# First input product of a hybrid decoder trunk: seven of fourteen column groups with 512-column head matmuls, their banks added up by VectorE

## What was changed

The gate and value groups (q = 0 to 3) and the z groups 11 to 13 take the up-product's form: for each bank and unit two k at a time, two head matmuls of 512 columns and two tail matmuls of 256. xbc and z group 10 keep their three matmuls of 256. In the seven wide groups VectorE reads every bank first, with a `tensor_reduce` that adds the bank's halves into SG, CP or ZX. ScalarE's sigmoid and silu then work in place in SBUF, and the values are multiplied by the gates from SBUF. `halves_summed(q, c)` stands at the head of VectorE's pass q, behind `read_y`; for q = 13 it stands after the loop, before `group_gate(3)`.

```
+WIDE_GROUPS = (*GLU_GATES, *GLU_VALUES, 11, 12, 13)
...
 ACT, pass q, bank c
+                    if q in GLU_GATES or q in WIDE_GROUPS and q in Z_GROUPS:
+                        act.wait_ge(bank_read, s.tile + 4 * q + c + 1)
+                    elif q not in GLU_VALUES:
                         act.wait_ge(cols_done, e * 4 + c - 3)
-                        act.activation(SG[:, c, :], bank[c][:, 0:SEQ], ACT.Sigmoid).then_inc(bank_read, 1)
+                        act.activation(SG[:, c, :], SG[:, c, :], ACT.Sigmoid).then_inc(gate_done, 1)
...
+                            z = ZX[:, 4 * (q - 10) + c, 0:SEQ]
+                            act.activation(z, z, ACT.Silu).then_inc(z_done, 1)
...
 DVE
             def group_gate(g):
-                dve.wait_ge(bank_read, SPANS["in0"].tile + 4 * (Z_GROUPS[g] + 1))
+                if g:
+                    dve.wait_ge(z_done, 4 * g)
...
+            def halves_summed(q, c):
+                dst = (SG[:, c, :] if q in GLU_GATES else
+                       CP[:, 4 * (q // 2) + c, CONF_TAPS - 1:CONF_TAPS - 1 + SEQ] if q in GLU_VALUES else
+                       ZX[:, 4 * (q - 10) + c, 0:SEQ])
+                dve.wait_ge(cols_done, (s.unit + 4 * (q + 1)) * 4 + c - 3)
+                if q in GLU_GATES and q:
+                    dve.wait_ge(value_done, 4 * (q // 2))
+                if q == 11:
+                    dve.wait_ge(conf_dve, CONF_OPS)
+                dve.tensor_reduce(dst, bank[c][:, :].rearrange("p (a t) -> p t a", a=2), AXX, ALU.add).then_inc(bank_read, 1)
...
                 if 0 < g <= GROUPS:
                     read_y(2 * g - 1)
+                if q in WIDE_GROUPS:
+                    for c in range(4):
+                        halves_summed(q, c)
                 if q in GLU_VALUES:
                     for c in range(4):
-                        dve.tensor_tensor(CP[:, j, CONF_TAPS - 1:CONF_TAPS - 1 + SEQ], bank[c][:, 0:SEQ], SG[:, c, :],
-                                          ALU.mult).then_inc(bank_read, 1)
+                        value = CP[:, 4 * (q // 2) + c, CONF_TAPS - 1:CONF_TAPS - 1 + SEQ]
+                        dve.wait_ge(bank_read, s.tile + 4 * q + c + 1)
+                        dve.wait_ge(gate_done, 4 * (q // 2) + c + 1)
+                        dve.tensor_tensor(value, value, SG[:, c, :], ALU.mult).then_inc(value_done, 1)
...
             e = SPANS["out0"].unit
+            for c in range(4):
+                halves_summed(s.groups - 1, c)
             group_gate(3)
...
 PE
+            def wide_block(q, u, c):
+                for first_k in range(4 * u, 4 * u + 4, 2):
+                    ks = range(first_k, first_k + 2)
+                    for k in ks:
+                        head = WHEAD[:, u % RING, k % 4 * CW + c * P:k % 4 * CW + (c + 1) * P]
+                        pe.matmul(bank[c][:, :], head, U[:, k, :], start=k == 0, stop=False)
+                    for k in ks:
+                        tail = WTAIL[:, u % RING, k % 4 * CW + c * P:k % 4 * CW + (c + 1) * P]
+                        mm = pe.matmul(bank[c][:, 0:SEQ], tail, U[:, k, 0:SEQ], start=False, stop=k == DT - 1)
```

More of the change, by code:

```diff
@@ L419, in build @@
         tap1_mlp, mask_ready = sem("tap1_mlp"), sem("mask_ready")
+        gate_done, value_done, z_done = sem("gate_done"), sem("value_done"), sem("z_done")
         conf_halved, ysq_halved = sem("conf_halved"), sem("ysq_halved")
@@ L604, in la_triangle @@
                     pool.wait_ge(la_ready, NT)
-                    pool.wait_ge(bank_read, SPANS["in0"].tile + 16)
+                    pool.wait_ge(value_done, CONF_TILES)
                 if m == 1:
@@ L922, in _ @@
                 for c in range(4):
-                    if q not in GLU_VALUES:
+                    if q in GLU_GATES or q in WIDE_GROUPS and q in Z_GROUPS:
+                        act.wait_ge(bank_read, s.tile + 4 * q + c + 1)
+                    elif q not in GLU_VALUES:
                         act.wait_ge(cols_done, e * 4 + c - 3)
                     if q in GLU_GATES:
-                        if q > 0:
-                            act.wait_ge(bank_read, s.tile + 4 * (q - 1) + c + 1)
-                        act.activation(SG[:, c, :], bank[c][:, 0:SEQ], ACT.Sigmoid).then_inc(bank_read, 1)
+                        act.activation(SG[:, c, :], SG[:, c, :], ACT.Sigmoid).then_inc(gate_done, 1)
                     elif q in XBC_GROUPS:
@@ L935, in _ @@
                             act.wait_ge(taps_done, 4 * (q - 1 - XBC_GROUPS[0]) + c + 1)
[L936 to L939, removed]
+                        if q == 10:
+                            act.activation(YP[:, c, 3:3 + SEQ], bank[c][:, 0:SEQ], ACT.Silu).then_inc(bank_read, 1)
+                        else:
+                            z = ZX[:, 4 * (q - 10) + c, 0:SEQ]
+                            act.activation(z, z, ACT.Silu).then_inc(z_done, 1)
                 if ssd:
@@ L959, in _ @@
                         j = 4 * (q // 2) + c
-                        act.wait_ge(bank_read, s.tile + 4 * q + c + 1)
+                        act.wait_ge(value_done, 4 * (q // 2) + c + 1)
                         act.activation(CA[:, j, :], CP[:, j, CONF_TAPS - 1:CONF_TAPS - 1 + SEQ], ACT.Identity,
@@ L1410, in group_gate @@
             def group_gate(g):
-                dve.wait_ge(bank_read, SPANS["in0"].tile + 4 * (Z_GROUPS[g] + 1))
+                if g:
+                    dve.wait_ge(z_done, 4 * g)
+                else:
+                    dve.wait_ge(bank_read, SPANS["in0"].tile + 4 * (Z_GROUPS[g] + 1))
                 dve.wait_ge(y_read, 2 * (g + 1))
@@ L1453, in _ @@
                     read_y(2 * g - 1)
+                if q in WIDE_GROUPS:
+                    for c in range(4):
+                        halves_summed(q, c)
                 if q in GLU_VALUES:
                     for c in range(4):
-                        j = 4 * (q // 2) + c
-                        dve.wait_ge(cols_done, e * 4 + c - 3)
-                        dve.wait_ge(bank_read, s.tile + 4 * (q - 1) + c + 1)
-                        dve.tensor_tensor(CP[:, j, CONF_TAPS - 1:CONF_TAPS - 1 + SEQ], bank[c][:, 0:SEQ], SG[:, c, :],
-                                          ALU.mult).then_inc(bank_read, 1)
+                        value = CP[:, 4 * (q // 2) + c, CONF_TAPS - 1:CONF_TAPS - 1 + SEQ]
+                        dve.wait_ge(bank_read, s.tile + 4 * q + c + 1)
+                        dve.wait_ge(gate_done, 4 * (q // 2) + c + 1)
+                        dve.tensor_tensor(value, value, SG[:, c, :], ALU.mult).then_inc(value_done, 1)
                 conf_adds(q, 0)
@@ L2179, in group_spread, with narrow_block @@
                 mm.then_inc(ynorm_spread, 1)
+            def wide_block(q, u, c):
+                for first_k in range(4 * u, 4 * u + 4, 2):
+                    ks = range(first_k, first_k + 2)
+                    for k in ks:
+                        if q == 0 and c == 0:
+                            pe.wait_ge(u_ready, k + 1)
+                        head = WHEAD[:, u % RING, k % 4 * CW + c * P:k % 4 * CW + (c + 1) * P]
[3 more added lines that the diff above has]
+                        mm = pe.matmul(bank[c][:, 0:SEQ], tail, U[:, k, 0:SEQ], start=False, stop=k == DT - 1)
+                return mm
+            def narrow_block(s, u, c):
+                dst = bank[c][:, 0:SEQ]
+                for k in range(s.kt):
+                    cols = slice(k * CW + c * P, k * CW + (c + 1) * P)
+                    head, tail = WHEAD[:, u % RING, cols], WTAIL[:, u % RING, cols]
+                    u_h, u_t = U[:, u * s.kt + k, 0:SEQ], U[:, u * s.kt + k, SEQ:2 * SEQ]
+                    pe.matmul(dst, head, u_h, start=u == 0 and k == 0, stop=False)
+                    pe.matmul(dst, head, u_t, start=False, stop=False)
+                    mm = pe.matmul(dst, tail, u_h, start=False, stop=u == s.units - 1 and k == s.kt - 1)
+                return mm
             def in0_group(q):
@@ L2190, in in0_group @@
                             pe.wait_ge(bank_read, s.tile + 4 * q + c - 3)
[L2191 to L2200, removed]
+                        if q in WIDE_GROUPS:
+                            mm = wide_block(q, u, c)
+                        else:
+                            mm = narrow_block(s, u, c)
                         mm.then_inc(cols_done, 1)
```

## What the kernel has to compute

```
proj = h @ w_in                                    # 256 x 2048 times 2048 x 7200
z, xbc, dt_raw, glu = split_cols(proj, [2048, 3072, 32, 2048])
xbc = silu(causal_dwconv(xbc, conv_w, conv_b))     # -> xs, bm, cm of the SSD scan
y = (ssd_chunked(...) + d_skip * xh) * silu(z)     # gated, then one RMS norm for each of 4 groups
y = rmsnorm(y.reshape(..., 4, -1), ssm_norm)
ua, ug = split(glu, 2)
u = causal_dwconv(ua * sigmoid(ug), conf_dw_w, conf_dw_b)   # 31 taps
u = silu(layernorm(u, conf_ln_g, conf_ln_b))
return concatenate([y, u]) @ w_out
```

## Where the time went without the edit

| | |
|---|---|
| median of 3 runs | 2606.19 us (2604.04 to 2606.27) |
| the profiled execution's own time | 2604.49 us |
| its span, first to last instruction | 2602.8 us |
| TensorE busy | 2572.1 us, 99% of the span |
| VectorE, ScalarE, GpSimd busy | 1737.0, 1396.4, 68.3 us |
| granted TensorE clock, mean | 0.999 |

### One profiled run, no edit

The page is one execution under the profiler, slowest core; times in us unless marked ns, Lnnn a source line. Parts: engine busy times, 40 slices in busy tenths (PEclk is TensorE's granted clock), DMA queues, the critical chain, the costliest instruction groups (busy, mean ns, idle before and its releaser), DMA issues.

```text
span 2602.8 us, 38974 instructions
## 1 busy us (share of the span) xinstructions
PE 2572.1 (99%) x14758; PEld 2236.0 (86%) x14758; DVE 1737.0 (67%) x2352; ACT 1396.4 (54%) x1911; POOL 68.3 (3%) x58
## 2 busy tenths in 40 slices
PE   7999999999999999999999999999999999999998
PEld 7999898888888888888888888888888888888887
DVE  4789966567755775576664666854577647764775
ACT  5588765456644554455544544654566535543554
POOL 2001210000000000000000000000000000000001
PEclk9999999999999999999999999999999999999999
DMA  6554444555555555555666566225655555555554
GB/s 219 169 179 146 130 132 164 192 195 190 192 192 188 187 193 193 188 185 181 202 208 196 170 184 193 66 70 186 214 194 185 189 192 194 187 188 192 192 174 166
DMA packets 238965, 465.70 MB, mean 179 GB/s; under 512 B 12558, under 2 KB 14206, under 8 KB 238718
## 3 DMA queue, kind: packets, MB, share of 16 engines
q1 hardware_dynamic: 237358, 461.77, 54.8%
q10 hardware_dynamic: 1488, 2.29, 0.3%
HBM read 461.94 MB, written 2.10 MB: 178 GB/s over the span
## 4 chain that ended last, share of the span: by engine, by line
PE 96%; DVE 1%; DMA 1%; ACT 1%; issue 0%; SPq 0%; ACTq 0%; DVEq 0%
PE bank L1882 33%; PE bank L1885 16%; PE bank L1919 10%; PE bank L1921 10%; PE bank L1920 10%; PE bank L2198 4%; PE bank L2199 4%; PE bank L2200 4%; PE bank L2367 1%; PE bank L2303 1%; PE bank L2243 1%; PE bank L2134 1%; DMA weight_raw<-in_ab_w_in 1%; PE bank L2348 0%; ACT weight_head L693 0%
## 5 line engine op out<-in xcount | busy, mean ns | idle before, releaser
L1197 DVE TENSOR_TENSOR weight_tail<-weight_raw,weight_head 128x2048 fp32r<-128x2048 f32 (+1 forms) x456 | 998.3, 2189 | 781.3 <-ACT weight_head L693 780.2
L693 ACT ACTIVATE weight_head<-weight_raw 128x2048 fp32r<-128x2048 f32 (+1 forms) x456 | 832.2, 1825 | 890.9 <-DMA weight_raw<-in_ffn_w_up 317.9
L1882 PE MATMUL bank<-norm_in,weight_head 128*128 128x512 f32 x3712 | 1167.5, 396 | 0.1
L1885 PEld LDWEIGHTS bank<-norm_in,weight_tail 128*128 128x128 f32 x3712 | 697.6, 188 | 164.2
L1885 PE MATMUL bank<-norm_in,weight_tail 128*128 128x256 f32 x3712 | 729.8, 278 | 0.0
L1882 PEld LDWEIGHTS bank<-norm_in,weight_head 128*128 128x128 f32 x3712 | 566.1, 189 | 1.4 <-issue 0.5
L1919 PE MATMUL bank<-weight_head,mixed 128*128 128x512 f32 x1088 | 425.1, 391 | 0.4 <-DVE weight_tail L1197 0.4
L1921 PE MATMUL bank<-weight_head,mixed 128*128 128x512 f32 x1088 | 423.7, 389 | 0.0
L1920 PE MATMUL bank<-weight_tail,mixed 128*128 128x512 f32 x1088 | 423.6, 389 | 0.0
L2198 PE MATMUL bank<-norm_in,weight_head 128*128 128x256 f32 x896 | 259.0, 289 | 3.4 <-DVE conf_pad L1459 1.3
L2199 PE MATMUL bank<-norm_in,weight_head 128*128 128x256 f32 x896 | 253.8, 283 | 0.0
(11 more groups left out here) (316 smaller groups left out, 1566.3 us busy)
## 6 DMA issues: line engine op xcount, KB each, us to landing
weight_raw<-in_ffn_w_up SPq DMA_DIRECT2D x176, 1024.0 KB, 5.0
weight_raw<-in_ffn_w_down SPq DMA_DIRECT2D x64, 1024.0 KB, 5.1
weight_raw<-in_cd_w_in SPq DMA_DIRECT2D x64, 1024.0 KB, 5.7
weight_raw<-in_ab_w_in SPq DMA_DIRECT2D x56, 1024.0 KB, 5.1
weight_raw<-in_ab_w_out SPq DMA_DIRECT2D x32, 768.0 KB, 4.3
weight_raw<-in_ffn_w_down SPq DMA_DIRECT2D x32, 768.0 KB, 4.4
weight_raw<-in_cd_w_out SPq DMA_DIRECT2D x32, 768.0 KB, 4.5
residual<-in_x SPq DMA_DIRECT2D x4, 512.0 KB, 5.6
```

The lines of the kernel that those rows point to most:

```text
L693: act.activation(WHEAD[:, off % RING, 0:kt * CW], WRAW[:, off % RING, 0:kt * CW], ACT.Copy)\
L1197: dve.tensor_tensor(WTAIL[:, off % RING, 0:kt * CW], WRAW[:, off % RING, 0:kt * CW], WHEAD[:, off % RING, 0:kt * CW].bitcast(F32), ALU.sub ...
L1882: pe.matmul(bank[c][:, :], head, rhs[:, u * s.kt + k, :], start=u == 0 and k == 0, stop=False)
L1885: mm = pe.matmul(bank[c][:, 0:SEQ], tail, rhs[:, u * s.kt + k, 0:SEQ], start=False, stop=u == s.units - 1 and k == s.kt - 1)
```

## On the chip

About level: a run takes 0.29% more time than it did.

The changed kernel takes 2613.68 us (median of 8 runs, 2611.60 to 2614.31) against 2605.98 for the kernel before on the same chip (8 runs): a ratio of 1.0029 [1.0020, 1.0038], slower by 7.7 us where 5.8 were forecast. The profiled execution took 2611.60 us, 7.1 us over the profiled execution of before; its span is 2609.8 us, 7.0 us longer.

The account below looks back on a forecast made before the run. TensorE, busy 99% of the span, was taken as the bound: waits of 11.05 us less a saving of 5.24 gave +5.8, so 2610.3 on the profiled execution and 2612.0 as median; range 2607.5 to 2616.5.

Parts of the forecast that it names:

- The saving: Seven wide groups of four units: each unit 5.57 instead of 5.76 us, at most 5.24 us in all.
- Groups 4 to 10: Between the wide groups: these keep their length, so the 1.05 us lateness at group 4 stands at group 11.
- The price of a read: VectorE's reduce of a bank in the wide groups: 0.68 us on 128 partitions, bounds 0.42 and 0.84 us.
- Reads behind the norms: Groups 12 to 13: read stands behind group_norm(1) and tails; 4.19 us from spread to TensorE, which waits 3.07 more.
- 3.1, 1.4, 2.0 and 3.5: TensorE's forecast idle times in us for VectorE's reduce before groups 1, 3, 4 and out0.
- Group 1: Start of group 1: VectorE's late tail stands ahead of the reads, so TensorE starts 1.23 us late.
- Rival 3: TensorE's clock falls behind the new waits before group 13 and out0, 2 us each: 2614 to 2616; chance 0.12.
- Slower pace behind a wait: Sign that the forecast is wrong: TensorE running slower after a wait; the forecast took no such loss.
- Group 13 into out0: Spread at 401.4, VectorE free for the norm at 402.9, out0 starts at 405.2: 5.5 us late, 3.45 of it wait.
- Rival 1: VectorE catches up before group_norm(2), which starts with the spread at 402.0: sum 4.5 to 5.0, 2611; chance 0.23.
- GpSimd's 0.5 us: Group 13: GpSimd's halved squares come about 0.5 us after TensorE's group_sum(2) wants them, a small new wait.
- To the end they stay: After out0's third unit: nothing later runs on its own clock, so the 5.8 us lateness stays to the end.

Follow-up runs that it names:

- the z groups alone: Kernel before with only z groups 11 to 13 wide, groups 0 to 3 as before: 2612.29 us, 1.0024 against the kernel before.
- the filled run: Changed kernel plus matmuls of unread result in TensorE's waits before groups 1, 13 and out0: 2612.15 us, 1.0025 against the kernel before.
- the z reads first: Changed kernel with VectorE reading groups 12 and 13 ahead of the norms: 2610.22 us, 1.0020 against the kernel before.
- five groups: Changed kernel with groups 12 and 13 narrow, reads of 0, 2 and 3 moved ahead: 2602.80 us, 0.9989; repeated 2602.62, 0.9986.
- six: Changed kernel with group 13 narrow, reads of 0, 2, 3 and 12 moved ahead: 2601.57 us, 0.9984; repeated 2602.00, 0.9984.
- the split form: Changed kernel, same reads, head matmul split into 256 and 256 columns except for the first k: 2614.34 us, 1.0031 against the kernel before.
- all five reads first: Changed kernel with VectorE's reads of groups 0, 2, 3, 12 and 13 moved ahead: 2604.71 us, 0.9998 against the kernel before.

## Looking back

### Why the prediction was right, and where its terms were off

- **The saving** was right: 5.57 for 5.76 us (in the z groups 5.65 for 5.83), and splitting the matmul takes it back. Groups 4 to 10 kept their length, as forecast: +1.07 at group 4 and at group 11.
- **The price of a read** was right (0.681 for 0.68).
- **Reads behind the norms** was right: from the spread to group 13 it is 4.19 us as forecast, with norm, tails and read in that order; the reads moved ahead of the norm take the wait away. The profile's idle figure is 2.71 and not 3.1 because it counts from the modelled end of the last matmul. The other waits, too, are shorter than the forecast's 3.1, 1.4, 2.0 and 3.5: 2.05, 0.94, 1.75 and 2.44.
- **Group 1** was off by 1.2 us: the late tail ahead of the reads was taken from one execution, where it started at 42.48; after the change it started at 41.27. Not the change does that, or not alone: with the z groups alone, where group 0 is as before, group 1 starts 0.59 earlier than in the profile of before. Where the rest of the 1.2 us comes from is not shown. With the waits filled, the forecast's positions from group 2 on are 0.9 to 1.0 too late, which is the 1.0 that they have at group 1 already.
- **The clock** was off the other way. Rival 3 had 0.12 with 2 us for each of two waits, and it happened at three: at group 1, 13 and out0. "Slower pace behind a wait" was one of the prediction's own signs of being wrong, and it came. Those in groups 1 and 13 cost TensorE some 1.56 us each, but by the filled run only 1.5 of the three together reached the end of the product. That nothing ran slow behind the waits of the earlier trace rows was no argument for longer ones. The two errors nearly cancel: at the third unit of out0 the forecast says 5.8 and the trace 6.40, which without the clock would be 4.90. That the sum came so close is luck; the waits behind VectorE's order are not.
- **Group 13 into out0**: the norm was forecast to start 1.5 us behind the spread, because VectorE is late. VectorE was as late as forecast (free at 403.09 for 402.9), but the spread was late too, by the fall in group 13 (402.78 for 401.4), so the norm waited 0.65 as it did before. Rival 1's condition came about and gained nothing, since out0 starts from the norm's start: 405.83 for 405.2. GpSimd's 0.5 us was no wait here for the same reason; where the clock doesn't slow group 13 it shows (0.3 with the waits filled, 1.26 with the z reads first, where the norm is later as well).
- **"To the end they stay"** was short by 0.6 us in this profile (7.0 at the end for 6.4) and by about as much again in the medians. The premise that nothing later has a timing of its own was wrong. In all 13 profiles of other kernels the lateness stays as it is from the third unit to 1200 us; by the end of the span each has lost 0.6 to 4.4 us more against the one profile of before, mostly at waits for VectorE near 1295, 1396 and 1865 us. The list of PE's waits names those at 1396 and 1865, before and in the second profile of the changed kernel (there 1.2 and 1.6 us):
```profile
PE bank L1919 <- DVE half L1204: 0.7, 1, 0.7
...
PE bank L1941 <- DVE half L1207: 1.7, 2, 1.2
PE bank L1904 <- DVE residual L1585: 1.6, 1, 1.6
```
The wait for the residual is 0 before, at most 0.1 after and 1.6 in that second profile, so it varies between executions of one kernel. Kernels that end the product early lose there too: five groups are 6.1 and 5.4 us early at the third unit, but only 2.8 and 3.2 by the medians. With a single profile of before, itself 1.5 us under its median, how much of this is chance and how much comes with the change can't be told; what sets these waits was not tried and stays open.

So the sum of the profile is 5.8 - 0.9 (group 1) + 1.5 (clock) + 0.6 (later) = 7.0; the 7.7 of the medians has an interval from 5.2 to 9.9.

The Trainium skill (VectorE: DVE Perf Modes, Rules for kernel authors) calls `tensor_reduce` the slowest of VectorE's operations and advises to restructure. The rows don't bear out the first: the reduce takes 0.68 us for 512 columns of a bank, `read_y`'s `tensor_tensor` over 512 columns of a bank 0.69, and the copy's 0.42 is for half as many. And moving the reads gave back more (some 8 us: +7.7 became -0.85) than shortening them (2.8).

### What to carry to other kernels

Who reads a bank matters less than what stands ahead of the read on that engine: look up the instruction in front of the new read, and if it waits for the engine that waits for the read, the wait follows from the order and can be worked out (here 4.19 us from the spread to group 13, as forecast). A saving of some tenths a unit is kept where the read stands ahead of such an instruction and pushes nothing else that is waited for, so convert only the groups where that holds: here five of the seven, with the reads moved ahead, make 0.9989 out of 1.0029, and six, one of which pushes a norm, no clearly different 0.9984. A position taken from one execution carries that execution's chances; a step that hangs on when a load landed deserves a range of its own.

### What the runs showed of the hardware that was not expected

- Half clock came behind single waits of 2.02 to 2.71 us and not behind 1.66 to 1.92; but 2.44 us brought it in four traces and not in a fifth (the split form), so the length of the wait alone doesn't decide. With the z reads first it came behind a wait of 1.12 us and 16 matmuls of one column, and the clock stayed at half for 6.83 us (windows, columns as above); with all five reads first it came behind a wait of 1.13 us and the same 16 matmuls:
```profile
407.45:410.86 3.41, 3.41 (x12) 2.93 (x12) 1.57 (x1) 3.39 (x4) 0.00 (x0) 0.50 0.43 166
410.86:414.28 3.42, 3.42 (x10) 2.65 (x9) 2.65 (x8) 1.28 (x2) 0.00 (x0) 0.50 0.00 0
```
- Matmuls whose result nobody reads, put into the waits, kept the clock up, and by the traces 1.5 us of the product came back (1.3 by the medians).
- A float32 `tensor_reduce` of 512 PSUM columns takes 683 ns on 64 partitions and 681 on 128.
